# A ring of twelve weight slots split into eight slots for w1 and w3 and eleven smaller tiles for w2

## The chip, the cores and the metric

The kernel runs on one core of a Trainium2 chip. The metric is the device time of one execution in microseconds (us); lower is better. TensorE (PE) does the matmuls, VectorE (DVE) and ScalarE (ACT) the elementwise work, GpSimd (POOL) little here. SyncE (SP) computes nothing: it is the queue from which all loads of weights are issued, in program order. A load raises a semaphore by 16 when it has landed. Everything is float32.

## The reference, cut to what matters

One block of short convolution, latent attention and retention, then a second block of dilated attention and convolution, and at its end a mixture of experts. Only that last part is touched. There are E = 16 experts, each takes cap = 64 of the 512 tokens, D = 1024, and its hidden width is 2816:

```python
def expert_choice_moe(h, w_router, w1, w3, w2):
    aff = softmax(einsum('bsd,de->bse', h, w_router))
    gate, idx = lax.top_k(aff.swapaxes(1, 2), cap)
    xe = jax.vmap(lambda hb, ib: hb[ib])(h, idx)
    def expert(args):
        xt, w1e, w3e, w2e = args
        return (jax.nn.silu(xt @ w1e) * (xt @ w3e)) @ w2e
    ye = lax.map(expert, (xe.swapaxes(0, 1), w1, w3, w2))
    ye = ye.swapaxes(0, 1) * gate[..., None]
    ...   # scattered back to the tokens and added
```

Each of w1 and w3 of an expert is 1024 x 2816 floats, w2 is 2816 x 1024: 11.5 MB each, 34.6 MB an expert, 553.6 MB in all, every byte read once.

## The kernel before

The two attention blocks fill the first 0.8 ms; then the experts run one after another, e = 0 to 15, the middle ones in hardware loops on each engine. In `expert` on PE, for one expert:

1. `up13(e, False)`: 8 steps over blocks of 128 rows of w1. A step is 12 matmul instructions on one 128 x 2816 tile of weights.
2. `up13(e, True)`: 8 such steps for w3.
3. `gather(e + 1)`: picks the tokens of the next expert out of the normalized rows, 64 instructions (line 1640). It doesn't run in the last expert.
4. 11 transposes of the hidden activations HH (line 1672), after DVE has multiplied silu(w1 part) by the w3 part (line 1192).
5. After ACT (line 688) and DVE (line 1198) have copied the transposed HT out of PSUM: the w2 product, 44 matmuls over 22 blocks of 128 hidden rows, 88 instructions (line 1683).
6. After DVE's copy of YE (line 1203): 8 scatter matmuls, 16 instructions (line 1695), each added to X by DVE (line 1208).

The weights pass through a ring of `SLOTS` = 12 slots of 128 x 2816 floats (1408 KB each). An expert is `CHUNKS` = 24 such chunks in the order of use: 8 of w1, 8 of w3, 8 of w2. w2 is read as `"e (h p j) d -> e h p (j d)"`, so that a partition's 11 rows of 1024 floats are one contiguous run, cut in four chunks of 2816 floats for each half h. Hidden unit p * 11 + j of a half then sits in partition p, and so the transposes read HH with a stride of 11 (`HHJ`). The w2 product has `CHUNK_FROM` and `CHUNK_TO` to know at which matmul a chunk is first needed and last used.

The rule of the ring: PE raises `ring_used` after each chunk, and SP, before it issues chunk n, waits until chunk n - 12 has been used (line 370), whatever matrix it belongs to. Ten chunks of expert 0 are fetched ahead, while PE is still in the second block, and two more when `op2_psum` tells that the buffer YT2 is free. SP issues nothing else in this stage, apart from the eight stores of the output at its end.

Of the kernel before, what the change touches and what calls it, by code (L numbers as in the profile page):

```python
# [32 lines left out]
P = 128  # L33
D = 1024
KD = D // P
S = 512
NT = S // P
META = 16
LT = S + META
# [11 lines left out]
E, CAP, FF = 16, 64, 2816  # L51
FH = FF // 2
FJ = FH // P
FCH = [(0, 512), (512, 512), (1024, 384)]
CHUNK_FROM = [0, 5, 11, 16]
CHUNK_TO = [5, 10, 16, 21]

TOTAL = 53200
SLOTS = 12
CHUNKS = 24  # L60
RH2 = FJ * D
W2_AT = 4 * FF
WS = SLOTS * FF
YT2_AT = WS - KD * S
WSLOT = KD * 544
# [70 lines left out]
def build(nc, x, meta, wd, w_uq, w_ukv, w_router, w1, w3, w2, prm, ident_d, tab_d, iota_d, mask_d, out):  # L136
    with ExitStack() as ctx:
# [4 lines left out]
        def sem(name):  # L142
            return ctx.enter_context(nc.semaphore(name))
# [83 lines left out]

        c2 = Carve(A, KD * LT, YT2_AT)
        U2f = c2(2048)
# [11 lines left out]
        tq_a, tq_b, tk_a, tk_b = (c2(4 * 64).rearrange("p (t c) -> p t c", t=4) for _ in range(4))  # L241
        YT2 = A[:, YT2_AT:WS].rearrange("p (k c) -> p k c", k=KD)
        TAP = [YT2[:, k, :] for k in range(KD)]
# [3 lines left out]

        RING = [A[:, i * FF:(i + 1) * FF] for i in range(SLOTS)]
        W2R = A[:, W2_AT:W2_AT + 2 * RH2].rearrange("p (h j c) -> p h j c", h=2, j=FJ)
# [3 lines left out]
        HHJ = HH.rearrange("p (c j) -> p j c", j=FJ)  # L253
        HT = ca(FJ * P).rearrange("p (j c) -> p j c", j=FJ)
# [31 lines left out]
        lg_sub lg_exp aff_ready affT_psum tk_ready tkT_psum gates_ready sel_ready gx_psum xe_ready s1_done hh_done  # L286
        ring_used ht_psum ht_evD ht_evA ye_ready sc_psum sc_add out_done act_own dve_own gp_own""".split()
# [3 lines left out]
        ring_in = [sem(f"ring_in{i}") for i in range(SLOTS)]  # L291

# [24 lines left out]
        def _(sp):  # L317
# [35 lines left out]

            w2v = w2.rearrange("e (h p j) d -> e h p (j d)", h=2, p=P)

            def chunk(e, n):
                if n < KD:
                    return w1v[e, n]
                if n < 2 * KD:
                    return w3v[e, n - KD]  # L360
                h, q = (n - 2 * KD) // 4, (n - 2 * KD) % 4
                return w2v[e, h][:, q * FF:(q + 1) * FF]

            def expert_loads(e, first):

                for n in range(CHUNKS):
                    if first and n == SLOTS - 2:
                        sp.wait_ge(s["op2_psum"], 8)
                    if not first or n >= SLOTS:
                        sp.wait_ge(s["ring_used"], e * CHUNKS + n - SLOTS + 1)  # L370
                    sp.dma_start(RING[n % SLOTS], chunk(e, n)).then_inc(ring_in[n % SLOTS], 16)

# [56 lines left out]
        def _(act):  # L429
# [252 lines left out]
            def expert(e, first):  # L682
                act.wait_ge(s["ring_used"], e * CHUNKS + KD)
# [11 lines left out]
        def _(dve):  # L695
# [492 lines left out]
            def expert(e, select_more, last_one):  # L1188

                dve.wait_ge(s["s1_done"], e + 1)  # L1190
                dve.wait_ge(s["ring_used"], e * CHUNKS + 2 * KD)
# [10 lines left out]
                dve.wait_ge(s["ring_used"], (e + 1) * CHUNKS)  # L1202
# [24 lines left out]
        def _(pe):  # L1227
# [415 lines left out]
            def up13(e, third):  # L1643

                bank = 3 if third else 0
                for k in range(KD):
                    n = k + (KD if third else 0)
                    slot = RING[n % SLOTS]
                    pe.wait_ge(ring_in[n % SLOTS], (2 * e + 1 + n // SLOTS) * 16)
                    for c, w in FCH:  # L1650
                        for f in range(2):
                            i = pe.matmul(PS[64 * f:64 * f + 64, bank + c // 512, 0:w], XE[:, k, :], slot[:, f * FH + c:f * FH + c + w],  # L1652
                                          start=k == 0, stop=k == KD - 1, skip_group_check=True)
                    i.then_inc(s["ring_used"], 1)

            def expert(e, first, last_one):
# [14 lines left out]
                for j in range(FJ):  # L1671
                    i = pe.transpose(PF[:, j * P:(j + 1) * P], HHJ[:, j, :], ident)  # L1672
                i.then_inc(s["ht_psum"], 1)
                pe.wait_ge(s["ht_evA"], e + 1)
                pe.wait_ge(s["ht_evD"], e + 1)
                for f in range(2):
                    for j in range(FJ):
                        for d in range(2):
                            at = 2 * j + d
                            if at in CHUNK_FROM:  # L1680
                                q = 2 * KD + 4 * f + CHUNK_FROM.index(at)
                                pe.wait_ge(ring_in[q % SLOTS], (2 * e + 2) * 16)
                            ins = pe.matmul(PS[64 * d:64 * d + 64, 6, :], HT[:, j, 64 * f:64 * f + 64], W2R[:, f, j, d * 512:(d + 1) * 512],  # L1683
                                            start=f == 0 and j == 0, stop=f == 1 and j == FJ - 1, skip_group_check=True)
                            if at in CHUNK_TO:
                                ins.then_inc(s["ring_used"], 1)
                pe.wait_ge(s["ye_ready"], e + 1)
# [126 lines left out]
```

## Time and profile before

| | |
|---|---|
| median of 3 runs | 2095.94 us (2095.89 to 2099.44) |
| the profiled execution | 2095.94 us |
| its span, first to last instruction | 2094.1 us, so 1.8 us lie around it |
| PE busy | 1845.3 us (88%) |
| DVE, ACT, POOL busy | 574.4, 232.1, 93.9 us |
| loads `arena<-in_w` (the ring) | 384 of 1408 KB, median 34.2 us from issue to landing |
| packets | 78,962, 594.06 MB |

The profile's lines are read so: "L1652 PE" is an instruction of line 1652 on PE; PEld is PE's weight load beside it; "arena" is the one large on-chip buffer in which every tile lies, PS is PSUM, in_w stands for w1, w3 and w2. SPq is the queue of SyncE. "x12" is a count. What stands in square brackets behind a row is the idle time before it and who ended it. In a table of windows the columns are: the stretch and its length, busy time and number of instructions of PE, PEld, DVE, ACT and POOL, the granted clock of PE (1.00 is full), the busy share of the 16 DMA engines, and GB/s. The share is worked out from the packets' own durations, which overlap a little, so 1.01 is full.

### The profile page before, as it was taken

The page shows a single profiled execution, that of the slowest core. Times are in us where ns is not written, and L with a number is a line of the kernel's source. Part 1 is how long each engine was busy: PE and PEld are TensorE (multiplying, and loading weights), DVE is VectorE, ACT ScalarE, POOL GpSimd, SP SyncE. Part 2 cuts the span into 40 slices and gives each one's busy share as a digit, 9 for nine tenths or more (in the row PEclk, how much of TensorE's full clock was granted, in tenths as well). Part 3 has the DMA queues.
Part 4 walks back from the last instruction along what each step waited for, and adds up shares of the span by engine and source line. Part 5 has one row for each costly group of instructions (what it writes and reads, how often), then busy time and mean ns, then how long its engine had stood idle before and what let it go on. Part 6 is the DMA issues. An engine that isn't in the chain of part 4 may idle for free.

```text
span 2094.1 us, 20750 instructions
## 1 busy us (share of the span) xinstructions
PE 1845.3 (88%) x8448; PEld 863.5 (41%) x8448; DVE 574.4 (27%) x1007; ACT 232.1 (11%) x448; POOL 93.9 (4%) x86
## 2 busy tenths in 40 slices
PE   7988999897687878999989989889889889889897
PEld 5545455443244444443433433433434424334332
DVE  2453254228996432101101101101011011011011
ACT  2130023104435210000000000000000000000000
POOL 0000000005730000000000000000000000000000
PEclk9899899999899887999999999999999999999999
DMA  6102020212110613999999999999999999999998
GB/s 240 41 0 81 0 81 1 80 41 78 43 41 1 260 72 157 424 424 426 425 425 425 426 425 426 426 426 426 425 426 426 425 426 425 426 426 425 426 425 347
DMA packets 78962, 594.06 MB, mean 284 GB/s; under 512 B 7800, under 2 KB 17144, under 8 KB 29640
## 3 DMA queue, kind: packets, MB, share of 16 engines
q1 hardware_dynamic: 78920, 593.48, 68.3%
q8 instruction: 29, 0.48, 0.1%
q14 instruction: 13, 0.11, 0.0%
HBM read 591.36 MB, written 2.10 MB: 283 GB/s over the span
## 4 chain that ended last, share of the span: by engine, by line
PE 60%; DMA 25%; DVE 10%; ACT 2%; issue 2%; SPq 0%; DVEq 0%; ACTq 0%
DMA arena<-in_w 24%; PE PS L1231 17%; PE PS L1683 14%; PE PS L1652 11%; PE PS L1640 6%; PE PS L1695 3%; DVE arena L1017 2%; PE PS L1672 1%; PE PS L1354 1%; PE PS L1414 1%; ACT arena L623 1%; DVE arena L777 1%; PE PS L1284 1%; PE PS L1444 1%; DVE arena L1054 1%
## 5 line engine op out<-in xcount | busy, mean ns | idle before, releaser
L1652 PE MATMUL PS<-arena 128*64 128x512 f32 (+1 forms) x3072 | 636.2, 562 | 90.0 <-DMA arena<-in_w 89.9
L1231 PE MATMUL PS<-arena 128*128 128x512 f32 (+6 forms) x1168 | 458.2, 552 | 3.9 <-DVE arena L988 1.4
L1652 PEld LDWEIGHTS PS<-arena 128*64 128x64 f32 x3072 | 210.9, 137 | 517.4 <-issue 365.7
L1683 PE MATMUL PS<-arena 128*64 128x512 f32 x1408 | 308.6, 596 | 20.3 <-ACT arena L688 19.7
L1231 PEld LDWEIGHTS PS<-arena 128*128 128x128 f32 (+1 forms) x1168 | 214.6, 198 | 229.6 <-issue 219.6
L1192 DVE TENSOR_TENSOR arena<-arena,PS 128x1408 f32<-128x1408 f32 x16 | 25.9, 1621 | 705.6 <-PE PS L1652 705.6
L1683 PEld LDWEIGHTS PS<-arena 128*64 128x64 f32 x1408 | 120.6, 138 | 197.3 <-issue 172.6
L1640 PEld LDWEIGHTS PS<-arena 128*128 128x128 f32 x1024 | 122.1, 201 | 10.3 <-issue 10.3
L1640 PE MATMUL PS<-arena 128*128 128x64 f32 x1024 | 124.3, 285 | 1.2 <-DVE arena L1181 1.2
L686 ACT ACTIVATE arena<-PS 128x1408 f32<-128x1408 f32 x16 | 21.5, 1343 | 730.8 <-PE PS L1652 730.8
L1203 DVE COPY arena<-PS 128x512 f32<-128x512 f32 x16 | 11.1, 691 | 302.3 <-PE PS L1683 302.3
L426 POOL TENSOR_TENSOR arena<-arena 128x512 f32<-128x512 f32 x60 | 86.6, 1475 | 146.0 <-ACT arena L602 146.0
L1695 PE MATMUL PS<-arena 64*128 64x512 f32 x256 | 77.1, 628 | 12.6 <-DVE arena L1203 12.6
L1208 DVE TENSOR_TENSOR arena<-arena,PS 128x512 f32<-128x512 f32 x128 | 77.9, 680 | 19.5 <-PE PS L1695 19.5
L688 ACT ACTIVATE arena<-PS 128x512 f32<-128x512 f32 x16 | 9.6, 597 | 523.1 <-PE PS L1672 523.1
L1695 PEld LDWEIGHTS PS<-arena 64*128 64x128 f32 x256 | 29.9, 185 | 60.6 <-DVE arena L1203 26.7
L777 DVE RECIPROCAL arena<-arena 128x512 f32<-128x512 f32 x16 | 53.6, 3353 | 0.6
L1017 DVE SCALAR_TENSOR_TENSOR arena<-arena 128x512 f32<-128x512 f32 x60 | 52.1, 935 | 0.0
L1559 PE MATMUL PS<-arena 128*64 128x128 f32 x256 | 21.9, 325 | 18.8 <-ACT arena L630 17.3
L602 ACT ACTIVATE arena<-arena 128x512 f32<-128x512 f32 x60 | 37.6, 709 | 0.0
L1517 PE MATMUL PS<-arena 128*128 128x128 f32 x32 | 7.1, 360 | 34.2 <-DVE arena L1056 34.2
L1186 DVE TENSOR_TENSOR arena<-PS,arena 128x512 f32<-128x512 f32 x16 | 11.1, 692 | 90.7 <-PE PS L1640 90.7
(243 smaller groups left out, 965.1 us busy)
## 6 DMA issues: line engine op xcount, KB each, us to landing
arena<-in_w SPq DMA_DIRECT2D x384, 1408.0 KB, 34.2
arena<-in_w_in SPq DMA_DIRECT2D x5, 2048.0 KB, 7.9
arena<-in_w_in SPq DMA_DIRECT2D x8, 1024.0 KB, 6.6
arena<-in_w_out SPq DMA_DIRECT2D x4, 2048.0 KB, 7.8
arena<-in_tab SPq DMA_DIRECT2D x1, 2304.0 KB
arena<-in_w_in SPq DMA_DIRECT2D x1, 2176.0 KB, 18.6
arena<-in_x SPq DMA_DIRECT2D x4, 512.0 KB, 6.4
out_x<-arena SPq DMA_DIRECT2D x8, 256.0 KB, 2.4
```

Source lines behind the costliest of these rows:

```text
L426: gp.tensor_tensor(acc, acc, TAP[m % 8], ALU.add).then_inc(s["tap_added"], 1)
L602: act.activation(TAP[m % 8], CU2[:, b, j:j + S], ACT.Copy, scale=w).then_inc(s["tap_ready"], 1)
L777: own(dve.reciprocal(e, e))
L1017: i = dve.scalar_tensor_tensor(CA[:, b, :], CU2[:, b, j:j + S], w, CA[:, b, :], ALU.mult, ALU.add)
L1192: dve.tensor_tensor(HH, S1, PF[:, 3 * 512:3 * 512 + FH], ALU.mult).then_inc(s["hh_done"], 1)
L1208: dve.tensor_tensor(xs, xs, PS[:, [3, 4, 5, 7][n % 4], :], ALU.add).then_inc(s["sc_add"], 1)
L1231: i = pe.matmul(dst, lhs(k), rhs(k), start=k == 0, stop=k == KD - 1)
L1559: ins = pe.matmul(PS[64 * f:64 * f + 64, 6, j * P:(j + 1) * P], V2[:, b * 512 + h * HD:b * 512 + (h + 1) * HD], PT2[:, f, b * P:(b + 1) * ...
L1640: i = pe.matmul(PS[:, 7, k * CAP:(k + 1) * CAP], H2N[:, t, k * P:(k + 1) * P], SEL[:, t, :], start=t == 0, stop=t == NT - 1)
L1652: i = pe.matmul(PS[64 * f:64 * f + 64, bank + c // 512, 0:w], XE[:, k, :], slot[:, f * FH + c:f * FH + c + w], start=k == 0, stop=k == KD ...
L1683: ins = pe.matmul(PS[64 * d:64 * d + 64, 6, :], HT[:, j, 64 * f:64 * f + 64], W2R[:, f, j, d * 512:(d + 1) * 512], start=f == 0 and j == 0 ...
L1695: pe.matmul(PS[:, [3, 4, 5, 7][n % 4], :], G[64 * d:64 * d + 64, t * P:(t + 1) * P], YE[64 * d:64 * d + 64, :], start=True, stop=True).the ...
```

## The change

The 12 slots become two sets on the same number of bytes: `W13`, eight slots of 128 x 2816, and `W2S`, `N2` = 11 tiles of 128 x 1024 (512 KB each). w1[k] and w3[k] of an expert share slot k: w3[k] waits until w1[k] has been used, and w1[k] of the next expert until w3[k] has been. w2 is 22 tiles, one for each of 22 blocks of 128 hidden rows; tile i goes to slot i mod 11 and waits until tile i - 11 has been used. SP still issues all in the order w1, w3, w2. In expert 0 eight tiles of w1 and then seven of w2 are fetched ahead, four more of w2 after `op2_psum`, and only then w3. PE waits at each w2 tile and tells SP after each. HH is read in contiguous pieces of 128, and the w2 product runs j outside and f inside.

```diff
-            w2v = w2.rearrange("e (h p j) d -> e h p (j d)", h=2, p=P)
...
-            def expert_loads(e, first):
-
-                for n in range(CHUNKS):
-                    if first and n == SLOTS - 2:
-                        sp.wait_ge(s["op2_psum"], 8)
-                    if not first or n >= SLOTS:
-                        sp.wait_ge(s["ring_used"], e * CHUNKS + n - SLOTS + 1)
-                    sp.dma_start(RING[n % SLOTS], chunk(e, n)).then_inc(ring_in[n % SLOTS], 16)
+            w2v = w2.rearrange("e (h j p) d -> e j h p d", h=2, p=P)
+
+            def expert_loads(e, w1_first):
+
+                for k in range(KD):
+                    if not w1_first:
+                        sp.wait_ge(s["w13_used"], e * (2 * KD) - KD + k + 1)
+                    sp.dma_start(W13[k], w1v[e, k]).then_inc(w13_in[k], 16)
+                if w1_first:
+                    for i in range(N2 - 4):
+                        sp.dma_start(W2S[i], w2v[e, i // 2, i % 2]).then_inc(w2_in[i], 16)
+                    sp.wait_ge(s["op2_psum"], 8)
+                    for i in range(N2 - 4, N2):
+                        sp.dma_start(W2S[i], w2v[e, i // 2, i % 2]).then_inc(w2_in[i], 16)
+                for k in range(KD):
+                    sp.wait_ge(s["w13_used"], e * (2 * KD) + k + 1)
+                    sp.dma_start(W13[k], w3v[e, k]).then_inc(w13_in[k], 16)
+                for i in range(N2 if w1_first else 0, 2 * N2):
+                    sp.wait_ge(s["w2_used"], e * (2 * N2) - N2 + i + 1)
+                    sp.dma_start(W2S[i % N2], w2v[e, i // 2, i % 2]).then_inc(w2_in[i % N2], 16)
...
-                    i = pe.transpose(PF[:, j * P:(j + 1) * P], HHJ[:, j, :], ident)
+                    i = pe.transpose(PF[:, j * P:(j + 1) * P], HH[:, j * P:(j + 1) * P], ident)
...
-                for f in range(2):
-                    for j in range(FJ):
-                        for d in range(2):
-                            at = 2 * j + d
-                            if at in CHUNK_FROM:
-                                q = 2 * KD + 4 * f + CHUNK_FROM.index(at)
-                                pe.wait_ge(ring_in[q % SLOTS], (2 * e + 2) * 16)
-                            ins = pe.matmul(PS[64 * d:64 * d + 64, 6, :], HT[:, j, 64 * f:64 * f + 64], W2R[:, f, j, d * 512:(d + 1) * 512],
-                                            start=f == 0 and j == 0, stop=f == 1 and j == FJ - 1, skip_group_check=True)
-                            if at in CHUNK_TO:
-                                ins.then_inc(s["ring_used"], 1)
+                for i in range(2 * FJ):
+                    j, f = i // 2, i % 2
+                    pe.wait_ge(w2_in[i % N2], (2 * e + i // N2 + 1) * 16)
+                    for d in range(2):
+                        ins = pe.matmul(PS[64 * d:64 * d + 64, 6, :], HT[:, j, 64 * f:64 * f + 64], W2S[i % N2][:, d * 512:(d + 1) * 512],
+                                        start=i == 0, stop=i == 2 * FJ - 1, skip_group_check=True)
+                    ins.then_inc(s["w2_used"], 1)
```

On SP, from the first load of expert 0 to its last, there stands before this (in_w is w1, w3 or w2; 128x2816 is one chunk):

```order
L371 DMA arena<-in_w 128x2816 [waits y2_done,yt2_evac]
L371 DMA arena<-in_w 128x2816 x9
L371 DMA arena<-in_w 128x2816 [waits op2_psum]
L371 DMA arena<-in_w 128x2816
L371 DMA arena<-in_w 128x2816 [waits ring_used] x12
```

and in the changed kernel (128x1024 is one w2 tile):

```order
L356 DMA arena<-in_w 128x2816 [waits y2_done,yt2_evac]
L356 DMA arena<-in_w 128x2816 x7
L359 DMA arena<-in_w 128x1024 x7
L362 DMA arena<-in_w 128x1024 [waits op2_psum]
L362 DMA arena<-in_w 128x1024 x3
L365 DMA arena<-in_w 128x2816 [waits w13_used] x8
L368 DMA arena<-in_w 128x1024 [waits w2_used] x11
```

The first half of w2 has moved ahead of all of w3, and the second half waits for a count that only the w2 product raises.

On PE, from the transposes of expert 0 into its w2 product, there stands before (HT comes from the transposes; ring_in4 to ring_in7 are the slots of the first four w2 chunks; one matmul here is two instructions of the trace):

```order
L1672 MATMUL PS<-arena 128x128 [waits hh_done]
L1672 MATMUL PS<-arena 128x128 x10
L1683 MATMUL PS<-arena 64x512 [waits ring_in4,ht_evD,ht_evA]
L1683 MATMUL PS<-arena 64x512 x4
L1683 MATMUL PS<-arena 64x512 [waits ring_in5]
L1683 MATMUL PS<-arena 64x512 x5
```

and in the changed kernel:

```order
L1667 MATMUL PS<-arena 128x128 [waits hh_done]
L1667 MATMUL PS<-arena 128x128 x10
L1675 MATMUL PS<-arena 64x512 [waits w2_in0,ht_evD,ht_evA]
L1675 MATMUL PS<-arena 64x512
L1675 MATMUL PS<-arena 64x512 [waits w2_in1]
L1675 MATMUL PS<-arena 64x512
```

The matmuls are as many; the waits at slots come after two matmuls each instead of after five or six.

## Rows read from the trace of the kernel before

**Rows 1.** The page, busy time and the span in 40 slices.
```profile
PE 1845.3 (88%) x8448; PEld 863.5 (41%) x8448; DVE 574.4 (27%) x1007; ACT 232.1 (11%) x448; POOL 93.9 (4%) x86
...
PEclk9899899999899887999999999999999999999999
DMA  6102020212110613999999999999999999999998
GB/s 240 41 0 81 0 81 1 80 41 78 43 41 1 260 72 157 424 424 426 425 425 425 426 425 426 426 426 426 425 426 426 425 426 425 426 426 425 426 425 347
```

**Rows 2.** Windows: busy time by engine, before the experts and in them.
```profile
core 0: us, PE busy (x) PEld busy (x) DVE busy (x) ACT busy (x) POOL busy (x), PEclk, DMA share, GB/s
...
773.00:816.50 43.50, 23.16 (x88) 17.27 (x90) 22.91 (x61) 2.58 (x3) 0.00 (x0) 0.51 0.00 0
...
1000.00:2000.00 1000.00, 893.09 (x4594) 385.65 (x4594) 124.49 (x208) 23.88 (x25) 0.00 (x0) 1.00 1.01 426
```

**Rows 3.** Waits: us in total, times, longest; PE, then SP's queue.
```profile
PE PS L1652 <- DMA arena<-in_w: 89.9, 119, 0.9
...
SPq L371 <- PE PS L1652: 304.7, 122, 52.5
SPq L371 <- PE PS L1683: 304.2, 107, 12.0
```

**Rows 4.** Timeline of PE, one middle expert: start, us, instructions; then later experts.
```profile
1403.73 2.58 PE L1652 MATMUL PS<-arena 128*64 128x512 f32 x12 [0.80 <-DMA arena<-in_w]
...
1406.24 7.36 PE L1640 MATMUL PS<-arena 128*128 128x64 f32 x64
...
1413.44 1.54 PE L1672 MATMUL PS<-arena 128*128 128x128 f32 x11
...
1416.20 19.11 PE L1683 MATMUL PS<-arena 128*64 128x512 f32 x88 [1.23 <-ACT arena L688]
...
1436.09 4.82 PE L1695 MATMUL PS<-arena 64*128 64x512 f32 x16 [0.79 <-DVE arena L1203]
...
1440.84 16.75 PE L1652 MATMUL PS<-arena 128*64 128x512 f32 x84
...
1485.05 2.58 PE L1652 MATMUL PS<-arena 128*64 128x512 f32 x12 [0.80 <-DMA arena<-in_w]
...
2054.27 2.58 PE L1652 MATMUL PS<-arena 128*64 128x512 f32 x12 [0.80 <-DMA arena<-in_w]
```

**Rows 5.** Timeline of PE, expert 0.
```profile
812.79 39.48 PE L1652 MATMUL PS<-arena 128*64 128x512 f32 x192
...
862.17 19.10 PE L1683 MATMUL PS<-arena 128*64 128x512 f32 x88 [1.23 <-ACT arena L688]
```

**Rows 6.** Timeline of SP's queue, two single loads; and line 371's issue to landing.
```profile
816.89 0.33 SPq L371 DMA_DIRECT2D arena<-in_w  x1
...
1419.17 0.33 SPq L371 DMA_DIRECT2D arena<-in_w  x1
...
DMA to landing us min/median/max: 5.8/34.2/36.3
```

**Rows 7.** Windows: loads of w_out (2 KB rows), start of the ring, output stores.
```profile
268.50:272.50 4.00, 4.00 (x10) 1.71 (x9) 0.00 (x0) 0.00 (x0) 0.00 (x0) 1.00 1.05 404
...
816.50:818.00 1.50, 1.50 (x12) 0.45 (x8) 0.00 (x0) 0.00 (x0) 0.00 (x0) 1.00 0.24 45
818.00:819.00 1.00, 1.00 (x8) 0.39 (x6) 0.00 (x0) 0.00 (x0) 0.00 (x0) 1.00 0.75 203
819.00:822.00 3.00, 3.00 (x18) 1.12 (x16) 0.00 (x0) 0.00 (x0) 0.00 (x0) 1.00 1.03 428
...
2087.80:2092.60 4.80, 1.96 (x7) 0.59 (x4) 3.17 (x6) 0.00 (x0) 0.00 (x0) 0.98 1.03 382
```

**Rows 8.** Timeline of PE, the w2 product of the last expert.
```profile
2061.49 19.30 PE L1683 MATMUL PS<-arena 128*64 128x512 f32 x76 [1.23 <-ACT arena L688]
...
2081.35 2.80 PE L1683 MATMUL PS<-arena 128*64 128x512 f32 x12 [0.57 <-DMA arena<-in_w]
```

More of the change, by code:

```diff
@@ L54 @@
 FCH = [(0, 512), (512, 512), (1024, 384)]
-CHUNK_FROM = [0, 5, 11, 16]
-CHUNK_TO = [5, 10, 16, 21]
 TOTAL = 53200
[L59 to L64, printed above, removed]
+R13, R2 = 0, KD * FF
+N2 = 11
+WS = R2 + N2 * D
 WSLOT = KD * 544
@@ L225, in build @@
         KRG = c1(160).rearrange("p (t c) -> p t c", t=5)
-        c2 = Carve(A, KD * LT, YT2_AT)
+        c2 = Carve(A, KD * LT, R2 + (N2 - 4) * D)
         U2f = c2(2048)
@@ L241, in build @@
         tq_a, tq_b, tk_a, tk_b = (c2(4 * 64).rearrange("p (t c) -> p t c", t=4) for _ in range(4))
-        YT2 = A[:, YT2_AT:WS].rearrange("p (k c) -> p k c", k=KD)
+        YT2 = A[:, R2 + (N2 - 4) * D:WS].rearrange("p (k c) -> p k c", k=KD)
         TAP = [YT2[:, k, :] for k in range(KD)]
@@ L245, in build @@
         LSQ = U2f.rearrange("p (b c) -> p b c", b=4)
-        RING = [A[:, i * FF:(i + 1) * FF] for i in range(SLOTS)]
-        W2R = A[:, W2_AT:W2_AT + 2 * RH2].rearrange("p (h j c) -> p h j c", h=2, j=FJ)
+        W13 = [A[:, R13 + k * FF:R13 + (k + 1) * FF] for k in range(KD)]
+        W2S = [A[:, R2 + i * D:R2 + (i + 1) * D] for i in range(N2)]
         H2N = A[:, WS + WSLOT:WS + WSLOT + NT * D].rearrange("p (t d) -> p t d", t=NT)
@@ L252, in build @@
         S1, HH = ca(FH), ca(FH)
-        HHJ = HH.rearrange("p (c j) -> p j c", j=FJ)
         HT = ca(FJ * P).rearrange("p (j c) -> p j c", j=FJ)
@@ L286, in build @@
         lg_sub lg_exp aff_ready affT_psum tk_ready tkT_psum gates_ready sel_ready gx_psum xe_ready s1_done hh_done
-        ring_used ht_psum ht_evD ht_evA ye_ready sc_psum sc_add out_done act_own dve_own gp_own""".split()
+        w13_used w2_used ht_psum ht_evD ht_evA ye_ready sc_psum sc_add out_done act_own dve_own gp_own""".split()
         s = {n: sem(n) for n in names}
@@ L290, in build @@
         ws_in = [sem(f"ws_in{i}") for i in range(2)]
-        ring_in = [sem(f"ring_in{i}") for i in range(SLOTS)]
+        w13_in = [sem(f"w13_in{i}") for i in range(KD)]
+        w2_in = [sem(f"w2_in{i}") for i in range(N2)]
         ws_level, level = [], [0, 0]
@@ L352, in _ @@
             w3v = w3.rearrange("e (k p) f -> e k p f", p=P)
-            w2v = w2.rearrange("e (h p j) d -> e h p (j d)", h=2, p=P)
[L356 to L362, printed above, removed]
-            def expert_loads(e, first):
-                for n in range(CHUNKS):
-                    if first and n == SLOTS - 2:
-                        sp.wait_ge(s["op2_psum"], 8)
-                    if not first or n >= SLOTS:
-                        sp.wait_ge(s["ring_used"], e * CHUNKS + n - SLOTS + 1)
-                    sp.dma_start(RING[n % SLOTS], chunk(e, n)).then_inc(ring_in[n % SLOTS], 16)
+            w2v = w2.rearrange("e (h j p) d -> e j h p d", h=2, p=P)
[16 more added lines that the diff above has]
+                    sp.dma_start(W2S[i % N2], w2v[e, i // 2, i % 2]).then_inc(w2_in[i % N2], 16)
             expert_loads(0, True)
@@ L682, in expert @@
             def expert(e, first):
-                act.wait_ge(s["ring_used"], e * CHUNKS + KD)
+                act.wait_ge(s["w13_used"], e * (2 * KD) + KD)
                 if not first:
@@ L1190, in expert @@
                 dve.wait_ge(s["s1_done"], e + 1)
-                dve.wait_ge(s["ring_used"], e * CHUNKS + 2 * KD)
+                dve.wait_ge(s["w13_used"], (e + 1) * (2 * KD))
                 dve.tensor_tensor(HH, S1, PF[:, 3 * 512:3 * 512 + FH], ALU.mult).then_inc(s["hh_done"], 1)
@@ L1201, in expert @@
                     select(e + 2)
-                dve.wait_ge(s["ring_used"], (e + 1) * CHUNKS)
+                dve.wait_ge(s["w2_used"], (e + 1) * (2 * N2))
                 dve.tensor_copy(YE, PS[:, 6, :]).then_inc(s["ye_ready"], 1)
@@ L1646, in up13 @@
                 for k in range(KD):
[L1647 to L1650, printed above, removed]
+                    pe.wait_ge(w13_in[k], (2 * e + (2 if third else 1)) * 16)
+                    for c, n in FCH:
                         for f in range(2):
-                            i = pe.matmul(PS[64 * f:64 * f + 64, bank + c // 512, 0:w], XE[:, k, :], slot[:, f * FH + c:f * FH + c + w],
+                            i = pe.matmul(PS[64 * f:64 * f + 64, bank + c // 512, 0:n], XE[:, k, :], W13[k][:, f * FH + c:f * FH + c + n],
                                           start=k == 0, stop=k == KD - 1, skip_group_check=True)
-                    i.then_inc(s["ring_used"], 1)
+                    i.then_inc(s["w13_used"], 1)
             def expert(e, first, last_one):
```

## The prediction

> **What bounds the kernel now.** I read the 40 slices first. PE is busy 88% of the span, which looks like a kernel bound by PE; but from the 17th slice on the DMA line stands at 9 (full) and moves 424 to 426 GB/s, slice after slice [rows 1]. The windows say it exactly: over 1000 us of the experts the DMA engines are full (share 1.01, 426 GB/s) and PE is busy 893.09 us at full clock [rows 2]. So there the weight stream sets the pace. One chunk is 128 x 2816 x 4 = 1,441,792 bytes. PE's starts on w3's last chunk, "A" from here on, are 1403.73, 1485.05 and, seven experts after the second, 2054.27: a period of (2054.27 - 1403.73)/8 = 81.32 us, or 3.388 us for each of 24 chunks [rows 4].
>
> Next the waits. PE waits for weights 119 times, 0.9 us at most [rows 3]: in every w3 phase it works a chunk off in 2.58 us and stands 0.80 until the next. SP waits for PE much longer in total, over 300 us at either product, but that costs nothing while the queue of issued loads is long: the median load lands 34.2 us after its issue [rows 6], ten chunks' worth. Keeping that queue filled is what the ring of twelve does.
>
> Last, one expert on PE [rows 4], from A = 1403.73: gather at +2.51, transposes at +9.71, the w2 product from +12.47 to +31.58, scatter to +37.18, then w1 of the next expert, 16.75 us for 84 instructions, 2.39 a chunk. PE's own work is 16 x 2.39 + 7.2 + 2.8 + 19.9 + 4.8 = 73 us of the 81.3. So PE has 8.3 us of slack an expert, and the stream has none. Any pause of the stream is paid in full.
>
> **The change, part by part.**
>
> *Bytes and instructions.* The same 34.6 MB an expert, the same number of matmuls. Loads go from 24 to 38 an expert. SP takes 0.33 us for one [rows 6], 12.5 us of more than 80, so SP isn't the bound. PE gets 22 waits in the w2 product where it had 8; 88 instructions and 8 waits take 19.11 us [rows 4], 0.217 each with the waits in them, and PE has slack behind that product. Nothing for either.
>
> *The transposes.* Contiguous reads in place of stride 11. All eleven take 1.54 us [rows 4]; the gain lies between 0 and a part of that. I take 0, since PE's 0.14 us for each is already short beside the 0.217 of a matmul of 512 columns. The strided matmul has no contiguous twin in these rows; even 0.5 us would be 7 us in the sum.
>
> *The stall, once an expert.* This is the main term. Before, SP runs twelve chunks ahead of use whatever the matrix. Now after w3's last tile only w2's first eleven tiles can be in the queue: tile 11 waits for the use of tile 0, and the next w1 stands behind tiles 11 to 21 on SP, although its eight slots are free since w3 has been used. Eleven tiles last 11 x 1.25 = 13.8 us. Tile 0 is used only after gather, transposes and copies: the product starts at A + 12.47, its first four instructions take 4 x 0.217 = 0.87. For the signal I take what the trace shows of the first chunk of that product: 12 instructions, 1416.20 + 2.61 = 1418.81, and SP's issue at 1419.17 [rows 4, 6], so 0.36. SP issues tile 11 at A + 13.70. By then the queue is dry. The load then pays its latency in the open: the shortest issue to landing of the 384 is 5.8 us, of a chunk that went into an empty queue, and 3.39 of that is data, so 2.41 is fixed [rows 6]. The windows agree in part: issue at 816.89, about 270 KB moved by 819, as much as 0.63 us at 428 GB/s, so the full rate in effect starts 1.5 us after the issue; the rest is the completion [rows 6, 7]. After that PE releases a tile every 0.87 us and the stream needs 1.25 for one, so w2's second half runs at stream pace, and w1 and w3 follow without a gap (w1's slots are free, w3[k] waits for w1[k], which is used 20 us before its turn).
>
> The period from A to A is then 13.70 + 2.41 + 0.1 (PE's start after a landing; no row isolates it, and 0 to 0.3 stays in the range) + 11 tiles + 16 chunks.
>
> *The rate of the tiles.* A row of a tile is 4,096 bytes, of a chunk 11,264. The trace has 2,048 byte rows of w_out at 404 GB/s, and the chunks at 426 [rows 2, 7]. With a fixed price per row on one of 16 engines: 2048 x 16/404 = 81.1 ns, 11264 x 16/426 = 423.1 ns, slope 0.0371 ns a byte, fixed 5.1 ns, so 4,096 bytes take 157 ns and a tile of 8 rows an engine 1.257 us (417 GB/s). Bounds: 1.231 at the chunks' rate, and 1.373 at the 382 GB/s of the output stores, 256 KB each with 2 KB rows [rows 7], the nearest row for a stream of small transfers. I take 1.255. Only the last eleven tiles count in the period; the first eleven run while the stream would stand anyway.
>
> Period: 13.70 + 2.41 + 0.10 + 13.80 + 54.21 = 84.22 us, 2.90 more than 81.32. From expert 1 to 15 that is 14 x 2.90 = 40.6 us.
>
> A rule of the Trainium skill speaks here (DMA: Bandwidth & Descriptors, the measured table under iDMA fabric): a lone stream of 1 MiB loads with 4 KiB rows, issued from SP, ran at 408.7 GB/s. By that figure a tile is 1.283 us, an estimate, and the sum would come out about 5 us later. The trace has no such stream.
>
> *Once, at the start.* Expert 0 has as many bytes fetched ahead as before, but they are w1 and half of w2. w3[k] is issued when w1[k] has been used, the first at about 816.89, which was the issue of w3[4] before; from 816.89 to w3[7]'s turn at 850 eight chunks come in time, so PE's first product still starts at 862.17 [rows 5]. But before, the stream ran on from 816.89 with all of w2 and expert 1. Now it stands from about 846, when w3 has landed, until tile 11 is issued at 862.17 + 0.87 + 0.36 = 863.40. A of expert 1 then is 863.40 + 2.41 + 0.10 + 13.80 + 54.21 = 933.9. Before it was, at stream pace, 2054.27 - 14 x 81.32 = 915.8. That costs 18.1 us. Was PE the bound there before? It reaches expert 1's w3 end behind the stream by less than that, and catches up by expert 3; at the end only the stream's line counts.
>
> *Once, at the end.* In the last expert there is no gather: the product starts 2061.49 - 2054.27 = 7.22 after A, tile 0 is used at +8.1, SP issues at +8.5, five us before the queue is dry, no stall. The last tile comes at A + 22 x 1.255 = 27.6 and needs four instructions, 0.9, and 0.2 of drain: 28.7. Before, the last chunk came at +27.08 and ran 2.80: 29.9 [rows 8]. A gain of 1.2.
>
> **Sum.** Against the profiled execution: span 2094.1 + 18.1 + 40.6 - 1.2 = 2151.6, and 1.8 around it: 2153.4 us. That execution's 2095.94 is also the median of the three runs. A slowdown of 2.7%.
>
> **The rivals.**
>
> *Small loads pay a price of their own.* For it: the output stores of 256 KB hold only 382 GB/s. Against: the loads of w_out with rows of 2 KB hold 404 [rows 7]. Price: a tile of 1.373. The period gets 11 x 0.118 = 1.3 more, 15 times with the first, and the end 22 x 0.118 = 2.6: 2153.4 + 19.5 + 2.6 = 2175.5 us. The Trainium skill has a rule this way (DMA: Bandwidth & Descriptors, Rules for kernel authors): for the full bandwidth make a load at least 1 MiB. Tiles are half of that. So far the trace bears it out little, as these stores run back to back.
>
> *The release comes before the queue is dry.* Then only the one-time cost and the rate stay: 2095.94 + 18.1 + 14 x 0.26 - 1.2 = 2116.5 us. It needs tile 0 used some 2.3 us sooner. For it only faster transposes, 1.54 us in all [rows 4]; against it the gather of 7.36, which the change doesn't touch.
>
> *PE's clock falls.* PE's longest wait grows and its busy share falls from 89% to 86%. For it: where PE was busy 23.16 of 43.50 us the granted clock was 0.51 [rows 2]. Against: it stays at 1.00 with the 89% of now, and the waits lie in the same places. At half clock gather, transposes and first tile take 9.8 us more before the release, 15 times: 2153.4 + 147 = 2300 us.
>
> *Not slower: contiguous tiles run faster.* A w2 tile is one contiguous 512 KB piece of memory, where a chunk had rows at a pitch of 45,056 bytes. If the w2 chunks were what holds the stream at 426 and their tiles ran faster, the stall would shrink in effect. It decides from the point where the exposed eleven tiles save the 2.90 and the eighteenth of the start, 18.1/14 = 1.3: 4.2 of 13.8 us, 546 GB/s, or a whole stream at 448. At 450 the time would be about 2091 us. Against: no stretch of the ring shows more than 428 [rows 1, 7], and w1 and w3, contiguous already, come at the same 3.388 as w2.
>
> **How the numbers follow.** The forecast 0.77, small loads 0.10, early release 0.05, clock 0.03, not slower 0.02, the rest (a slower mishap that I don't see) 0.03. The range goes from 2134 to 2176: below, the restart at 1.5 in place of 2.41 (-14) and tiles at the chunks' rate (-4); above, the case of small loads. What can be told from no change is 0.2%, 4 us. Faster 0.02, the same 0.01, slower 0.97.
>
> **What would show it.** In the profile after, the DMA share of the experts at 0.97 and some 411 GB/s instead of 426; a window of a few us without traffic near A + 13 to A + 15 in every expert, and of 18 us in expert 0; A to A at 84.2; SP's longest waits at the w2 product; PE's waits in w3 unchanged. Wrong if the share stays at 1.01 with a period above 82 (then the small loads), if the period is 81.3 to 82 (early release), or if the granted clock is under 1.00.

## The result and the profile after

The changed kernel takes 2182.28 us (median of 4 runs, 2180.38 to 2185.73) against 2097.69 us, a ratio of 1.0405 (95% interval 1.0387 to 1.0422): 4.0% slower, where 2.7% was forecast, and above the range's upper end of 2176. The direction and the place were right, the price of the main term was not.

The page of the changed kernel, to be held against [rows 1]:

```profile
span 2183.4 us, 21575 instructions
...
PE 1871.6 (86%) x8448; PEld 843.5 (39%) x8448; DVE 574.4 (26%) x1007; ACT 232.2 (11%) x448; POOL 93.9 (4%) x86
...
DMA  6102010221110516999999999999999999999998
GB/s 230 39 6 72 6 72 1 77 77 39 39 40 36 243 39 240 424 373 421 393 392 424 396 393 426 390 397 418 388 421 399 389 423 393 392 426 384 397 415 354
```

The DMA digit still reads 9; only the GB/s line shows the change: slices that lay at 424 to 426 now swing between 384 and 426, with one at 373 that holds the stall of expert 0. The window over 1000 us of experts (columns as in [rows 2]) says 403 GB/s in place of 426, with PE at full clock:

```profile
1000.00:2000.00 1000.00, 858.82 (x4338) 348.50 (x4340) 115.36 (x195) 23.30 (x24) 0.00 (x0) 1.00 0.99 403
```

PE's timeline of expert 0 and 1, and the last w3 tile of expert 15; [rows 4, 5] are the same places before:

```profile
863.26 1.37 PE L1667 MATMUL PS<-arena 128*128 128x128 f32 x11
865.87 17.09 PE L1675 MATMUL PS<-arena 128*64 128x512 f32 x76 [1.23 <-ACT arena L685]
883.17 1.08 PE L1675 MATMUL PS<-arena 128*64 128x512 f32 x4 [0.21 <-DMA arena<-in_w]
...
904.17 9.36 PE L1647 MATMUL PS<-arena 128*64 128x512 f32 x36 [2.16 <-DMA arena<-in_w]
...
941.43 2.58 PE L1647 MATMUL PS<-arena 128*64 128x512 f32 x12 [0.81 <-DMA arena<-in_w]
...
2144.41 2.58 PE L1647 MATMUL PS<-arena 128*64 128x512 f32 x12 [0.84 <-DMA arena<-in_w]
```

From expert 1 to 15 the period is (2144.41 - 941.43)/14 = 85.93 us. It was 81.32, and 84.22 was forecast. Single experts lie between 85.39 and 86.82. The 0.8 us wait ahead of each w3 tile is as it was, but there are more such waits, to be held against the 119 of [rows 3]; SP's own waits stand below them:

```profile
PE PS L1647 <- DMA arena<-in_w: 143.9, 178, 2.2
...
SPq L365 <- PE PS L1647: 518.8, 128, 51.7
SPq L368 <- PE PS L1675: 276.9, 174, 29.3
```

PE now waits ahead of w1 tiles too. That says that the stream comes later, and not why; the stream itself has to be looked at. In expert 0 it stands almost still from the landing of w3 to the issue of tile 11, as forecast (17 us, at 2 GB/s):

```profile
850.00:866.98 16.98, 15.75 (x113) 10.87 (x111) 4.51 (x8) 0.60 (x1) 0.00 (x0) 1.00 0.01 2
```

One middle expert has A = 1542.18. SP issues tile 11 at 1555.74, and the windows are laid from that issue. A window counts each packet whole, by when it starts:

```profile
1542.18 2.58 PE L1647 MATMUL PS<-arena 128*64 128x512 f32 x12 [0.81 <-DMA arena<-in_w]
...
1543.74:1553.74 10.00, 9.52 (x81) 8.47 (x77) 3.21 (x4) 0.44 (x1) 0.00 (x0) 1.00 1.03 410
1553.74:1555.74 2.00, 1.25 (x6) 0.57 (x8) 1.30 (x5) 0.15 (x1) 0.00 (x0) 1.00 0.44 174
1555.74:1557.74 2.00, 2.00 (x12) 0.86 (x10) 0.00 (x0) 0.00 (x0) 0.00 (x0) 1.00 0.51 88
1557.74:1559.74 2.00, 2.00 (x12) 0.76 (x10) 0.00 (x0) 0.00 (x0) 0.00 (x0) 1.00 0.82 322
1559.74:1561.74 2.00, 2.00 (x12) 0.79 (x10) 0.00 (x0) 0.00 (x0) 0.00 (x0) 1.00 1.02 258
1561.74:1563.74 2.00, 2.00 (x12) 0.86 (x10) 0.00 (x0) 0.00 (x0) 0.00 (x0) 1.00 1.03 410
```

The queue runs dry as forecast (174, then 88 GB/s), and the release is as forecast: 13.56 us after A, 13.70 in the sum. Two things aren't. The tiles move at 410 GB/s where I had 417, and between 4 and 6 us after the issue the stream dips a second time, to 258 GB/s at a share of 1.02: the engines hold packets, but these take longer than usual. One sign of the prediction failed as well: SP's longest waits aren't at the w2 product (L368, 276.9 us in total) but still at w3's wait for w1 (L365, 518.8 us). The share of 0.99 was forecast as 0.97, and the rate of 403 GB/s as 411.

### The profile page after: what moved, and what is told of

The parts are those of the page before. It is cut to its first block, busy times and chain, and to the rows that moved or that the text cites. A ratio compares the mean times of both kernels' runs of the same rounds, so it can differ in the third digit from the quotient of the medians.

```text
span 2183.4 us, 21575 instructions
## 1 busy us (share of the span) xinstructions
PE 1871.6 (86%) x8448; PEld 843.5 (39%) x8448; DVE 574.4 (26%) x1007; ACT 232.2 (11%) x448; POOL 93.9 (4%) x86
## 4 chain that ended last, share of the span: by engine, by line
PE 43%; DMA 39%; DVE 10%; issue 3%; SPq 3%; ACT 2%; DVEq 0%; ACTq 0%
DMA arena<-in_w 39%; PE PS L1228 17%; PE PS L1675 7%; PE PS L1637 6%; PE PS L1647 5%; DVE arena L1014 2%; SPq L356 2%; PE PS L1667 1%; PE PS L1351 1%; PE PS L1411 1%; ACT arena L620 1%; DVE arena L774 1%; PE PS L1281 1%; PE PS L1441 1%; DVE arena L1051 1%
## 5 line engine op out<-in xcount | busy, mean ns | idle before, releaser
L1647 PE MATMUL PS<-arena 128*64 128x512 f32 (+1 forms) x3072 | 650.9, 565 | 144.1 <-DMA arena<-in_w 143.9
L1647 PEld LDWEIGHTS PS<-arena 128*64 128x64 f32 x3072 | 203.8, 137 | 593.3 <-issue 325.4
L1675 PE MATMUL PS<-arena 128*64 128x512 f32 x1408 | 319.3, 599 | 28.8 <-ACT arena L685 19.7
L1675 PEld LDWEIGHTS PS<-arena 128*64 128x64 f32 x1408 | 110.0, 137 | 227.9 <-issue 134.1
```

The source lines that it names most:

```text
L1647: i = pe.matmul(PS[64 * f:64 * f + 64, bank + c // 512, 0:n], XE[:, k, :], W13[k][:, f * FH + c:f * FH + c + n], start=k == 0, stop=k == K ...
```

## The experiments

A is PE's start on w3's last tile, the period is from A to A, taken over experts 3 to 15. All kernels ran beside the kernel before, whose median was 2099.10 to 2101.18 us there.

| kernel | median us | ratio (95% interval) | period us |
|---|---|---|---|
| before | 2097.69 | | 81.32 |
| changed | 2182.28 | 1.0405 (1.0387 to 1.0422) | 85.94 |
| ring before, w2 in 512 KB tiles | 2116.77 | 1.0081 (1.0060 to 1.0102) | 82.38 |
| the same rows, loads of 1 to 1.5 MB | 2117.49 | 1.0080 (1.0063 to 1.0097) | 82.37 |
| split, w2 in 1408 KB chunks | 2184.57 | 1.0407 (1.0385 to 1.0429) | 85.93 |
| changed, one w1 tile ahead | 2132.37 | 1.0151 (1.0128 to 1.0173) | 82.40 |
| changed, gather behind the product | 2132.53 | 1.0164 (1.0144 to 1.0183) | 82.42 |
| changed, tiles 11 and 12 together | 2182.99 | 1.0395 (1.0378 to 1.0413) | 85.88 |
| changed, tiles 11 to 13 together | 2196.78 | 1.0466 (1.0448 to 1.0483) | 86.55 |
| split in chunks, two w1 chunks ahead | 2115.11 | 1.0077 (1.0060 to 1.0094) | 81.32 |
| before, w2 with rows of 22.5 KB | 2097.36 | 0.9985 (0.9975 to 0.9995) | 81.02 |
| before, all rows 22.5 KB, strided gather | 2127.38 | 1.0126 (1.0108 to 1.0144) | 81.99 |
| before, all rows 22.5 KB, plain gather | 2090.23 | 0.9951 (0.9938 to 0.9965) | 80.43 |

**Is it the tiles or the lookahead?** The theory is that the queue runs dry; the rival is that small loads are dear in themselves. The first run gives the tiles the long lookahead of the ring:

```diff
-            w2v = w2.rearrange("e (h p j) d -> e h p (j d)", h=2, p=P)
+            w2v = w2.rearrange("e (h j p) d -> e h j p d", h=2, p=P)
...
+                for i in range(2 * FJ):
+                    q = ((i + 1) * D - 1) // FF
+                    if q > last:
+                        sp.wait_ge(s["ring_used"], e * CHUNKS + 2 * KD + q - SLOTS + 1)
+                        last = q
+                    h, j = i // FJ, i % FJ
+                    sp.dma_start(W2R[:, h, j, :], w2v[e, h, j]).then_inc(w2_in[q], 16)
```

> The kernel before with its ring rule (wait for the chunk twelve back) and its order of loads, but w2 comes as 22 contiguous tiles of 128x1024 (512 KB, rows of 4 KB), issued in eight groups of 2 or 3. So it has the size and the rows of the changed kernel without its short lookahead. If the stream that runs dry is the cause: no dry queue, the tiles at 1.25 to 1.28 us instead of 1.232, a period of 81.7 to 82.4 us an expert, 2101 to 2113 us in all. If small loads carry a price of their own: a period of about 85 to 86 us and 2150 to 2180 us.

Two starts on w3's last tile, one expert apart, and the window of the experts:

```profile
1415.14 2.58 PE L1660 MATMUL PS<-arena 128*64 128x512 f32 x12 [0.82 <-DMA arena<-in_w]
...
1497.52 2.58 PE L1660 MATMUL PS<-arena 128*64 128x512 f32 x12 [0.84 <-DMA arena<-in_w]
...
1000.00:2000.00 1000.00, 881.38 (x4527) 362.14 (x4524) 122.97 (x206) 23.28 (x24) 0.00 (x0) 1.00 1.02 420
```

82.38 us: 16 chunks at 3.388 leave 28.17 for 22 tiles, 1.28 each, 409 GB/s. So the tiles by themselves cost 1.06 us an expert, 0.8% in all. (The total, 2116.77 us, lies 4 us above what I had expected; 3 of them are that I had set it off from 2096, and the kernel before ran at 2099 beside it.) The rate agrees with the figure for 4 KiB rows (408.7 GB/s) that the prediction cited from the Trainium skill (DMA: Bandwidth & Descriptors, iDMA fabric); my interpolation from the 2 KB rows gave 417. With this I read 3.56 us of the changed kernel's period as the stall.

**Rows or size of a load?** The next run brings the tiles of a group in one load, with rows of 4 KB as they were:

```diff
+                for q in range(8):
+                    sp.wait_ge(s["ring_used"], e * CHUNKS + 2 * KD + q - SLOTS + 1)
+                    tiles = [i for i in range(2 * FJ) if ((i + 1) * D - 1) // FF == q]
+                    h, j0, m = tiles[0] // FJ, tiles[0] % FJ, len(tiles)
+                    sp.dma_start(W2R[:, h, j0:j0 + m, :], w2v[e, h][:, j0:j0 + m, :]).then_inc(w2_in[q], 16)
```

> The ring before with w2 in eight loads of two or three tiles each (1 or 1.5 MB), rows still 4 KB. Against the run with 22 loads of 512 KB, whose period was 82.38 us (1.28 us a tile, 409 GB/s), only the number and size of the loads changes. If the length of the rows sets the rate: 82.4 us again and about 2116 us. If the size of the load does: 81.3 to 81.5 us and about 2100 us.

82.37 us against 82.38. It is the length of the rows; that a load is 512 KB or 1.5 MB makes no difference in a full queue. The rule of the Trainium skill that the prediction cites (DMA: Bandwidth & Descriptors, Rules for kernel authors), at least 1 MiB a load for the full bandwidth, isn't borne out by these two runs: with the same rows, 512 KB loads are as fast as loads of 1 to 1.5 MB.

**Does the stall go when the queue is longer or the release earlier?** I tried it in two ways. The first puts one w1 tile of the next expert ahead of w2's second half (here in a loop over e whose body begins with it):

```diff
+                for k in range(KD):
+                    if k == 1:
+                        for i in range(N2, 2 * N2):
+                            w2_load(e - 1, i)
+                    sp.wait_ge(s["w13_used"], e * (2 * KD) - KD + k + 1)
+                    sp.dma_start(W13[k], w1v[e, k]).then_inc(w13_in[k], 16)
```

> The changed kernel, with the first w1 tile of the next expert issued between w2's tile 10 and tile 11; its slot has been free since w3's first tile was used. 3.39 us more in the queue cover the wait for tile 0's use. If the dry queue is the cause: nearly full stream in the middle experts, period 81.8 to 82.4 us, the cost at expert 0 still 15 to 20 us, 2119 to 2129 us in all. If the cost lies in the tiles or in PE's many waits: no gain, 2180 us. If one tile is too little because the release plus restart takes more than 3.4 us beyond the drain: between, some 2140 us.

The second moves the gather behind the product on PE, and `gather_out` behind YE's copy on DVE:

```diff
-                if not last_one:
-                    gather(e + 1)
                 pe.wait_ge(s["hh_done"], e + 1)
...
+                if not last_one:
+                    gather(e + 1)
                 pe.wait_ge(s["ye_ready"], e + 1)
```

> The changed kernel with the gather for the next expert moved behind the w2 product on PE (DVE's evacuation and selection moved with it); loads are untouched. Tile 0 is used 5 to 7 us earlier after w3's last tile, before the queue is dry. If the distance from w3's landing to tile 0's use is the cause: no dip in the middle experts, period 81.8 to 82.4 us, the cost at expert 0 smaller by 5 to 7 us (about 15), 2113 to 2125 us in all. If the tiles themselves or the order of SP cost: 2170 to 2180 us.

82.40 and 82.42: both give the period of tiles with the long lookahead, to 0.04 us. They touch different engines and have only the dry queue in common, so the stall is shown to be that. The totals lie 3.4 and 7.5 us above what I had expected. Some 3 us of each are that I had set them off from 2096 and the kernel before ran at 2099 beside them; the other 4 of the second run I haven't traced.

**What does the restart cost?** The next run has the changed split, but large chunks:

```diff
+                for q in range(4 if w1_first else 0, 8):
+                    sp.wait_ge(s["w2_used"], e * 8 - 4 + q + 1)
+                    sp.dma_start(W2C[q % 4], w2v[e, q // 4][:, (q % 4) * FF:(q % 4 + 1) * FF]).then_inc(w2_in[q % 4], 16)
```

> The changed kernel with the split of the slots and its order of loads, but w2 in 128x2816 chunks as before: four slots, eight chunks, chunk q waits for the use of chunk q-4. If my stall term is right and what it lacks comes only from small tiles fed one at a time into the dry queue: release 2.61 us after the product's start in place of 0.87, period 12.47 + 2.61 + 0.36 + 2.41 + 0.10 + 13.55 + 54.21 = 85.7 us, in all 2096 + 20 + 14 x 4.4 = about 2177 us. If every restart of the stream costs 1.8 us more than my 2.41, whatever the size of the load: 87.5 us and about 2203 us.

85.93, and 85.7 by the sum. (The period equals the changed kernel's by chance: a later release, but no 4 KB rows.) Its windows, from SP's issue of the first chunk after the stall at 1555.69:

```profile
1555.69:1557.69 2.00, 2.00 (x12) 0.77 (x10) 0.00 (x0) 0.00 (x0) 0.00 (x0) 1.00 0.61 124
1557.69:1559.69 2.00, 2.00 (x12) 0.79 (x10) 0.00 (x0) 0.00 (x0) 0.00 (x0) 1.00 0.90 383
1559.69:1561.69 2.00, 2.00 (x12) 0.86 (x10) 0.00 (x0) 0.00 (x0) 0.00 (x0) 1.00 1.05 445
```

There is no second dip: 445 GB/s where the changed kernel has 258. SP issued 15.30 us after A (1540.39) where the sum has 15.44, so the restart took 0.36 us more than 2.41 with chunks, and the total of 2184.57 us lies 7.6 above the 2177 expected, 3 of them again from the 2096. The rival that every restart costs 1.8 more is out. The next two runs feed the tiles in twos and threes:

```diff
-                    sp.wait_ge(s["w2_used"], e * (2 * N2) - N2 + i + 1)
+                    if i < N2 or i >= N2 + 2:
+                        sp.wait_ge(s["w2_used"], e * (2 * N2) - N2 + i + 1)
+                    elif i == N2:
+                        sp.wait_ge(s["w2_used"], e * (2 * N2) + 2)
```

> The changed kernel, but tile 11 isn't issued when tile 0 has been used: 11 and 12 are issued together when tile 1 has been used, 0.87 us later; from 13 on as before. Measured for the changed kernel: a period of 85.94 us, 1.4 to 1.6 above what the release, 2.41 fixed, and tiles of 1.28 give. In its trace the stream dips a second time 4 us after the restart. Theory: single 512 KB loads, 0.86 us apart into a dry queue, let the DMA engines run dry and start cold a second time; then two together avoid it, and the period is 12.31 + 1.74 + 0.36 + 2.41 + 0.10 + 11 x 1.28 + 54.21 = 85.2 us, some 11 us less in all than the changed kernel. Rival: the dip belongs to every restart with small tiles; then the delay of 0.87 adds: 86.8 us, 13 us more in all.

> As the run with two, but tiles 11, 12 and 13 are issued together when tile 2 has been used, 1.74 us later than tile 11 in the changed kernel. If feeding one by one is what causes the second dip: 12.31 + 2.61 + 0.36 + 2.41 + 0.10 + 14.08 + 54.21 = 86.1 us a period, the same total as the changed kernel within 3 us. If the dip comes with every restart: 87.7 us and some 26 us more in all. If two together leave part of the dip and three none, this run shows 86.1 while that with two shows more than 85.2.

From an issue at 1385.25 the run in twos shows, from 2 to 6 us after it:

```profile
1387.25:1389.25 2.00, 2.00 (x12) 0.76 (x10) 0.00 (x0) 0.00 (x0) 0.00 (x0) 1.00 0.96 377
1389.25:1391.25 2.00, 2.00 (x12) 0.79 (x10) 0.00 (x0) 0.00 (x0) 0.00 (x0) 1.00 0.98 375
```

I take from each period what release, 2.41, 0.10, the tiles or chunks, and 54.21 give. What is left over is 1.60 us when tiles come one by one (85.94 less 84.34), 0.67 in twos (85.88 less 85.21), 0.47 in threes (86.55 less 86.08) and 0.22 with chunks (85.93 less 85.71). The packets bear this out. Over experts 3 to 14, what starts between 2 and 8 us after the issue falls short of a steady stream (410 GB/s, or 426 with chunks) by as much as 1.26 us of transfer one by one, 0.59 in twos, 0.45 in threes and 0.08 with chunks; in the first 2 us all four lose about the same, 1.4 to 1.6. So what is left over is the second dip, to about 0.3 us.

Neither theory hit: feeding one by one explains about 1 us of the 1.6, and some 0.5 stays with small tiles in the two ways tried. Why a packet takes long the second time isn't settled; the trace shows only that it does. For the total nothing is won, since waiting for tile 1 or 2 delays the release by 0.87 or 1.74: 2182.99 us in twos, where the theory had some 11 less than the changed kernel, and 2196.78 in threes, 14.5 more than the changed kernel, where it had the same within 3. The longer period makes 9 of these 14.5.

**Is anything left of the split itself?** This run has chunks, and two of w1 ahead (the loop is as above, with `k == 2` and `w2_load` of chunks):

```diff
+                    if k == 2:
+                        for q in range(4, 8):
+                            w2_load(e - 1, q)
```

> The split of the changed kernel with w2 in 128x2816 chunks, and two w1 chunks of the next expert issued ahead of w2's second half. That undoes both causes found for the middle experts, the dry queue and the 4 KB rows, and leaves the split itself and expert 0. If these are all: a period of 81.3 us as before and only the start lost, 18 to 20 us less the two chunks (6.8) that now fill the wait: 10 to 14 us above the kernel before, about 2111 us. If the split costs in every expert by itself: a period above 82 us and 2125 us or more.

The period is 81.32 us, to the hundredth that of before. In all 15.6 us stay, a little more than the 10 to 14 expected: by the profile 14.4 come in expert 0 and 0.9 behind A of the last expert. The split costs nothing in a middle expert when the queue stays filled and the rows stay long.

**A better kernel.** The price of a row should work in the other direction too. First w2 alone, in the ring before:

```diff
+                    if two:
+                        h, q = (n - 2 * KD) // 4, (n - 2 * KD) % 4
+                        at = (n % SLOTS) * FF
+                        sp.dma_start(A[:, at:at + 2 * FF], w2v[e, h][:, q * FF:(q + 2) * FF]).then_inc(ring_in[n % SLOTS], 16)
```

> The kernel before with w2 in four loads of 128x5632 (rows of 22.5 KB) in place of eight of 128x2816; w1 and w3 unchanged, release of slots two chunks at a time. Measured: 160.1 ns for a row of 4096 bytes on an engine (1.28 us a tile) and 423.5 ns for one of 11264, which is a fixed 9.6 ns a row and 0.0367 ns a byte. If that price is one per row, whatever its length: 64 rows of 4.8 ns less on each engine, a period of 81.0 us, 4 to 5 us less in all than the kernel before. If long rows are cut up anyway or the rate has its ceiling: 81.3 us and no difference.

The period fell to 81.02 as expected; the total by 0.15% (interval 0.05 to 0.25), where 0.2% was expected. Then all weights:

```diff
-            w1v = w1.rearrange("e (k p) f -> e k p f", p=P)
+            w1v = w1.rearrange("e (p k) f -> e p (k f)", p=P)
...
-                        i = pe.matmul(PS[:, 7, k * CAP:(k + 1) * CAP], H2N[:, t, k * P:(k + 1) * P], SEL[:, t, :], start=t == 0, stop=t == NT - 1)
+                        i = pe.matmul(PS[:, 7, k * CAP:(k + 1) * CAP], H2X[:, t, k, :], SEL[:, t, :], start=t == 0, stop=t == NT - 1)
```

> The kernel before and its ring of twelve chunks, but all weights come in pairs of chunks, rows of 22.5 KB: w1 and w3 are read with partition p holding the rows 8p to 8p+7, so the gather takes every eighth column, and the slots are released two at a time; the last two chunks of the last expert come singly. w2 alone in this form brought the period from 81.32 to 81.02 us, 0.038 a chunk. If the price is per row: 24 x 0.038 = 0.9 us, a period of 80.4 us and 12 to 14 us less than the kernel before, about 2085 us. If the stream has a ceiling near 428 GB/s or the coarser release starves it: 81 us or more, and no more than 4 us less.

This missed: it is 1.3% slower. PE is busy 93%, and the gather takes twice its time [rows 4]:

```profile
1434.02 15.50 PE L1647 MATMUL PS<-arena 128*128 128x64 f32 x64
1449.32 2.55 PE L1680 MATMUL PS<-arena 128*128 128x128 f32 x11
...
1425.00:1434.00 9.00, 9.00 (x48) 3.06 (x44) 0.00 (x0) 0.00 (x0) 0.00 (x0) 1.00 1.02 436
...
1436.00:1440.00 4.00, 4.00 (x18) 4.00 (x18) 0.21 (x1) 0.00 (x0) 0.00 (x0) 0.81 1.05 451
1440.00:1445.00 5.00, 5.00 (x23) 5.00 (x23) 0.00 (x0) 0.00 (x0) 0.00 (x0) 0.50 1.01 433
```

Was it the granted clock or the stride that doubled the gather? Two places tell it: the very first gather, ahead of the experts, which runs at 0.50 from its start to its end, and the weight loads (PEld, in ns) of the gather above while the clock was still 1.00. The last two lines show the first gather and a middle one in the kernel before:

```profile
799.97 15.49 PE L1647 MATMUL PS<-arena 128*128 128x64 f32 x64 [1.19 <-DVE arena L1188]
L1647 PEld LDWEIGHTS PS<-arena x19: 312/335/338, 1434.0 to 1438.3; 128*128 128x128 f32 x19
...
795.26 13.89 PE L1640 MATMUL PS<-arena 128*128 128x64 f32 x64 [1.19 <-DVE arena L1181]
L1640 PEld LDWEIGHTS PS<-arena x64: 186/192/193, 1406.2 to 1413.3; 128*128 128x128 f32 x64
```

The strided gather takes 15.5 us whether PE's granted clock is 0.50 (1.2 GHz) throughout, as in the first one, or 1.00 for its first 4.5 us, as in the one above; its instructions start 0.24 us apart at either level, and 0.115 apart without the stride. So it is the weight loads, which now step over eight floats and take 335 ns in place of 192, that double the gather, and not the clock. The clock goes from 1.00 to 0.50 within the gather, although PE had been working without a pause; that costs on top, in the transposes behind it (2.55 us against 1.54) and, in every fifth expert, where it stays low into the w2 product, there too (20.5 us against 19.1). Those experts take 83.1 us and the others 81.5 to 81.7, which gives the 81.99 of the table. PE's work grows by 9 us, 8 of them in the gather, and becomes the bound, though the stream runs at 433 to 436 GB/s ahead of the gather. So I took the stride out: ACT writes H2N in the gather's order.

```diff
-                act.activation(H2N[:, t, :], X[:, t, :], ACT.Copy, scale=rstd[:, t:t + 1]).then_inc(s["h2n_ready"], 1)
+                act.activation(H2W[:, t], X[:, t, :].rearrange("p (c k) -> p c k", k=KD), ACT.Copy, scale=rstd[:, t:t + 1]).then_inc(s["h2n_ready"], 1)
```

> As the run with rows of 22.5 KB for all weights, but ACT writes the normalized rows in the order in which the gather reads them, so that its weight loads are contiguous again (in that run they had a stride of 8, the gather took 15.5 us in place of 7.36 and PE's granted clock fell to 0.50 in it, so that PE and not the stream set the period of 81.65 us). If the strided weight loads brought the clock down: gather 7.4 us at full clock, PE with slack again, and the stream sets a period of 80.4 us by the price per row, about 2085 us, 12 to 14 us less than the kernel before. If the clock falls there because PE waits less: the gather stays at 15 us and the total near 2125 us. If only the stream is limited, at 426 to 428 GB/s: 81.0 to 81.3 us and about 2095 to 2100 us.

```profile
1408.38 7.36 PE L1647 MATMUL PS<-arena 128*128 128x64 f32 x64
...
1000.00:2000.00 1000.00, 889.15 (x4639) 395.58 (x4639) 124.81 (x208) 23.88 (x25) 0.00 (x0) 1.00 1.00 430
```

The gather is at 7.36 us and full clock again, the stream at 430 GB/s, the period 80.43 against 80.4 expected. So the stride was the cause of both, the long gather and the fall of the clock; that the clock fell because PE waited less is out, since in expert 0 of the kernel before PE also works 39.48 us without a pause [rows 5] ahead of the gather, which then takes 7.36 us at a clock of 1.00. At 0.9951 (0.9938 to 0.9965) this kernel is 0.5% faster than the one before, some 11 us where 12 to 14 were expected, and the fastest of all here. The loads have grown with the rows, to 2816 KB; that the size doesn't matter was shown only for rows of 4 KB and loads of 0.5 to 1.5 MB.

## Why the prediction missed, step by step

By the profiles the span came out 31.8 us above the sum, 2183.4 against 2151.6. The steps in their order:

- *The stream is the bound and PE has slack*: right. The window of the experts fell from 426 to 403 GB/s, and in both runs that filled the queue it rose to 420 and the period fell to 82.4.
- *The stall*: right in place and mechanism. The release came 13.56 us after A against 13.70, sooner by what the transposes gained. In the sum eleven tiles last 13.8 us, a little longer than 13.70; the queue is dry all the same, since the data of a load moves before it lands (174 GB/s in the 2 us ahead of the issue).
- *Restart 2.41 us*: this is the step that failed. I took it from loads of 1408 KB and applied it to tiles of 512 KB that come one by one. With chunks it holds to 0.2 in the period (0.36 with the release as measured); with tiles 1.6 us come on top, 14 times, 22 us. The runs put a second dip of the stream in its place, most of which goes when tiles 11 and 12 come together; why its packets take long stays open. The first load's latency said nothing of what the third load meets. My range held 1.5 to 2.41 for this term, and nothing above.
- *The tile's rate*: 1.255 taken, 1.28 measured, inside the bounds. 0.28 us a period, 4 us. The figure cited from the Trainium skill (408.7 GB/s) was the better guess, against my line through the 2 KB rows.
- *Transposes at no gain*: a small miss. Eleven take 1.37 us in place of 1.54, so the product starts 12.31 after A, not 12.47: 0.16 us a period won. Together 1.60 + 0.28 - 0.16 = 1.72, against 85.93 - 84.22 = 1.71; that this adds up is no proof, since the 1.60 is what was left over.
- *Start*: from the product's start in expert 0 to A of expert 1 I had 933.9 - 862.17 = 71.7 us, and it took 941.43 - 865.87 = 75.6. Second dip and rate are 1.9 of these 3.9 us. A wait of 2.16 us ahead of a w1 tile of expert 1, in the timeline above, where its neighbours wait 0.8, is 1.4 more; its cause I haven't tested, and 0.6 stay unaccounted for.
- *End*: 2183.4 - 2144.41 = 39.0 us against 39.8 before, a gain of 0.8 where 1.2 was forecast; 22 tiles at 1.28 in place of 1.255 are 0.6 and would explain all of the difference.
- *Ahead of the experts*: the product of expert 0 starts 3.7 us later than in [rows 5], though nothing there was changed. Runs of the kernel before spread from 2095.1 to 2102.5 us as well, and the profiled execution of before was one of its shortest; in the profiles of three kernels that keep its ring (w2 in tiles, and the two with rows of 22.5 KB and a plain gather) the product starts at 865.84, 867.38 and 866.26.
- *Rivals*: small loads at 1.373 gave 2175.5, near the result, but for the wrong reason: in the full queue they run at 1.28, and their size makes no difference there. That it came near was luck. Early release, a falling clock and faster tiles didn't happen in the changed kernel. One sum of the last rival is off: eleven tiles, 5.77 MB, in 13.8 - 4.2 = 9.6 us would be some 600 GB/s and not 546; nothing else hangs on it.

## What to carry to other kernels

When a ring is split by matrix, ask for each pool how far ahead the queue reaches at the moment when its consumer starts, in microseconds of transfer: the wait at the head of one in-order queue stops the loads behind it, even those whose slots are free. One load of another pool placed ahead of that wait (3.4 us of transfer) took back 3.5 of 4.6 us an expert. Count the loads as well as the slots: in the kernel before, from 1000 us on, SP's issue of a chunk took over 1 us, and not 0.33, all 193 times that ten chunks hadn't landed yet, and there were never more than ten of them, although the ring has twelve slots. And where the stream is the bound, the length of its rows was worth more here than the number of its loads.

## What the runs showed of the hardware that I had not expected

- The price of a row: 4,096 bytes take 160.1 ns on an engine (1.28 us for 8) and 11,264 take 423.5, which is 9.6 ns a row and 0.0367 ns a byte; two forecasts made from it, 81.0 and 80.4 us with rows of 22,528 bytes, came out at 81.02 and 80.43.
- A stream restarted with single 512 KB loads dips again 4 to 6 us after the issue (258 GB/s), with 1408 KB loads it doesn't (445 GB/s). When the first two tiles come together, 375 to 377 GB/s are left in the same place.
- A gather of 64 instructions whose weight loads had a stride of 8 floats took 15.5 us in place of 7.36 (335 ns a weight load in place of 192), at a granted clock of 1.00 and of 0.50 alike.
- PE's granted clock fell to 0.50 in the middle of unbroken work, in that gather, and stayed at 1.00 when the stride was removed. The transposes before the change read with a stride of 11 and kept 1.00, so the stride alone isn't the condition; what is wasn't tried.
